# A hybrid bidirectional encoder layer on 8 cores: last-stage slots laid over the tokens, recurrence steps at other units, token loads issued by ScalarE into four slots

## The chip, the cores and the metric

The kernel runs on the eight cores of one Trainium2 chip. Each core owns 64 of the 512 tokens (SEQ // 8) and works alone: there is no exchange between cores. The metric is device microseconds of the slowest core. TensorE has a granted clock of 1.2 or 2.4 GHz; in the rows 1.00 is 2.4 GHz.

## The reference, cut to what matters

```python
u = rmsnorm(h, pre_g)                      # h: 512 tokens x 4096
proj = u @ w_in                            # one projection, columns split among the mixers
q_att, k_att, v_att, x_lru, q_mem, z_att, z_lru, z_mem = jnp.split(proj, idx, axis=-1)
y_att = windowed_gqa_sink(rope(q_att), rope(k_att), v_att, sink)       # +-128 tokens, 16 heads, 4 kv heads
xc = centred_depthwise_conv(x_lru, conv_w, conv_b)                     # width 4, 1024 channels
y_lru = rglru(xc, forward) + rglru(xc, backward)                       # gates, decay a, scan over all 512 tokens
y_mem = memory_cross_attention(q_mem, mem, mem_g, w_mem_kv)            # 256 memory tokens, 4 heads
y = concat([rmsnorm(y_att) * silu(z_att), rmsnorm(y_lru) * silu(z_lru), rmsnorm(y_mem) * silu(z_mem)])
out = h + rmsnorm(y @ w_out, post_g)
```

A core needs the recurrence inputs for all 512 tokens (a scan runs over the whole sequence), keys and values for 320 tokens (its own and 128 at each side), and everything else for its own 64.

## The kernel before, in words

The work is a list ORDER of 480 units, each of them matrix products with two 128-row tiles of one weight block. A **light** unit ("L", job, pair) multiplies the core's own 64 tokens with a block 512 columns wide; its weights are used as they were loaded, in float32 (L638, and L613 or L627 for a few jobs). A **heavy** unit ("H", block, pair) produces projected channels for 512 tokens (blocks 0 and 1, x of the recurrence) or 320 tokens (block 2 the keys, block 3 the values). For it, ScalarE splits off a high part of weights and tokens (`split` L845, `x_high` L854 or L860), VectorE the low part (L1102; L1112 or L1123), and TensorE does three products per tile (L657, L658, L659).

Units follow a written order: stage A, units 0 to 63, has block 0 with the first three jobs; stage B, units 64 to 191, block 1 (14 light units, then 2 heavy ones, eight times); stage C, units 192 to 255, block 2; stage D, units 256 to 319, block 3 (both: 6 light, 2 heavy, eight times); stage E, units 320 to 447, light units with the memory attention between them; the last stage F, units 448 to 479, light units of w_out. Each unit adds one to the semaphore `unit_done`.

Every engine walks the same list of units, and beside unit u does what a table puts there: LRU_R_AT and LRU_I_AT say behind which units TensorE does the two gate products of a recurrence tile (L688), LRU_AT and LRU_E_AT where ScalarE and VectorE do the rest of that tile (convolution L1231 and L1236, tanh L939 and L956, decay L947, square L951, root L959, scans L1263 and L1265, sum L1268). YLRU_AT turns the finished recurrence output (L696), GATE_LRU_AT and GATE_STEPS place the five steps of its norm and gate: square L1039, sum L814, root L1042, product L1326, turning back L820, packing L1334. An engine works strictly in this order.

Loads are all issued by SyncE (SP), in the order LOADS, sorted by `load_turn`: a load stands so many units ahead of its use. Each waits first until the slot that it overwrites is free (`unit_done`), and whatever stands behind it in the list waits as well. Slots: three for heavy weights (raw_h, 512 KB), seven for light weights (raw_l) and eight more in stages A and B (raw_more). From unit 320 on a load is 1 MB (a quad, two units), and has three wide slots made of raw_l pairs and five further ones (last_x, last_a, last_h), which lie over buffers of the heavy units and of the tokens and are free behind unit 319. The eight slots together hold 8 MB. Tokens of stage A come through three slots x_raw; `x_load` waits until ScalarE and VectorE have done with the pair three before (L531 is the wait on VectorE's, L532 on ScalarE's part), and stands on SP among the weights.

Of the kernel before, what the change touches and what calls it, by code (L numbers as in the profile page):

```python
# [136 lines left out]
XR, X_RAW = 2, 3  # L137
# [5 lines left out]
def load_turn(u):  # L143
# [4 lines left out]
    if u > HEAVY_UNITS[-1]:  # L148
        return u - min(2 * (QR + QR_MORE), SHORT_AHEAD + (u - HEAVY_UNITS[-1]) // 4)
# [7 lines left out]
LOADS = sorted(HEAVY_UNITS + LIGHT_LOADS, key=load_turn)  # L157
# [7 lines left out]
def ring_of_lights():  # L165
# [4 lines left out]
    for u in LIGHT_LOADS:  # L170
        if u < HEAVY_UNITS[-1]:
            s = min(range(LR + LR_MORE if u < C_AT else LR), key=lambda i: (last[i], i))
        else:
            if wide is None:
                wide = [max(last[2 * q], last[2 * q + 1]) for q in range(QR)] + [heavy_end(H_V)] * QR_MORE
                last.update({LR + LR_MORE + q: w for q, w in enumerate(wide)})
# [6 lines left out]
def heavy_end(h):  # L183
    return UNIT_OF["H", h, PAIRS - 1]


LIGHT_SLOT, LIGHT_BEFORE = ring_of_lights()


def job_end(j):  # L190
    return UNIT_OF["L", j, job_pairs(j) - 1]
# [49 lines left out]
GATE_STEPS = ((1, 2, 3, 5, 7), (1, 2, 3, 5, 7), (1, 2, 2, 3, 4))  # L241
FIN_AT = X_FREE + 6


def hymba(nc, xT, memT, params, rope_kc, rope_ks, w_in, w_mk, w_mv, w_out, lru_w, band, ident_c, pairsum_c, x_own,
          post_c, out):
    ctx = ExitStack()
    with ctx:
# [114 lines left out]
        T = Region(xa_at, xb_at)  # L363
# [73 lines left out]
        def light_room(load):  # L437
# [4 lines left out]
            return raw_l[:, 2 * q:2 * q + 2, :, :].rearrange("p a k c -> p (a k) c") if q < QR else raw_last[q - QR]  # L442
# [83 lines left out]
        def _(sp):  # L526
            def x_load(p):
                if p >= X_RAW:
                    sp.wait_ge(x_lod, p - X_RAW + 1)
                    sp.wait_ge(x_kept, 2 * (p - X_RAW + 1))  # L530
                    sp.wait_ge(x_rest, 2 * (p - X_RAW + 1))  # L531
                    sp.wait_ge(x_squared, p - X_RAW + 1)  # L532
                sp.dma_start(x_raw[:, p % X_RAW, :, :], xT[p]).then_inc(x_in[p % X_RAW], 16)
# [1055 lines left out]
```

## Time and profile before

| | us |
|---|---|
| median of 2 runs | 869.8 (869.03 to 870.57) |
| the profiled execution, its own time | 871.46 |
| its span, on the slowest core (core 3) | 869.6 |
| TensorE busy | 807.4 (93%) |
| VectorE, ScalarE busy | 357.9, 328.6 |
| bytes moved by one core | 270.70 MB, mean 311 GB/s |

The page is read from the top: busy time of each engine, the same in 40 slices of the span with the share of busy DMA engines and the GB/s below, then the chain of work that ended last. A busy share is a mean over stages with different limits, so the rows below are by stage.

### The profile page before, as it was taken

What the parts mean: (1) busy time and instruction counts of PE and PEld (TensorE: products, weight loads), DVE (VectorE), ACT (ScalarE), POOL (GpSimd) and SP (SyncE); (2) the same over time, 40 slices, a digit from 0 to 9 for tenths busy, and PEclk for the clock granted to TensorE, in tenths of its full rate; (3) what the DMA queues carried; (4) which work ended last, traced back from release to release, by engine and by line L of the source; (5) the groups of instructions that cost most, each with busy time, mean ns of one, the idle gap of its engine ahead of it and who ended that gap; (6) DMA issues with size and microseconds to landing.
All of it is one profiled execution on the core that took longest, in us unless ns stands there. A gap on an engine that the chain in (4) does not pass through costs nothing.

```text
span 869.6 us, 10268 instructions; the slowest of 8 cores (858.7 to 869.6 us)
## 1 busy us (share of the span) xinstructions
PE 807.4 (93%) x3952; PEld 473.7 (54%) x3952; DVE 357.9 (41%) x611; ACT 328.6 (38%) x532; POOL 107.7 (12%) x92
## 2 busy tenths in 40 slices
PE   4899998999999999999989899999999999999854
PEld 2566555555554555575755667566654446555211
DVE  2374432623536343466777754354221121111312
ACT  3445434533254534427687543345321111111211
POOL 1243422100000000000333344000000000000010
PEclk9999999999999999999999999999999999999999
DMA  8999999999999999899999989997999999999995
GB/s 255 337 312 324 309 275 314 330 326 327 325 334 324 338 325 331 280 312 331 317 328 313 292 227 261 302 302 246 319 340 318 339 341 337 334 329 343 336 341 177
DMA packets 63793, 270.70 MB, mean 311 GB/s; under 512 B 7104, under 2 KB 7680, under 8 KB 53248
## 3 DMA queue, kind: packets, MB, share of 16 engines
q1 hardware_dynamic: 62448, 267.79, 95.6%
q10 hardware_dynamic: 1296, 2.25, 0.9%
q8 instruction: 32, 0.52, 0.2%
q14 instruction: 17, 0.14, 0.1%
HBM read 268.96 MB, written 1.05 MB: 310 GB/s over the span
## 4 chain that ended last, share of the span: by engine, by line
PE 63%; DMA 19%; DVE 8%; ACT 6%; issue 2%; SPq 1%; DVEq 0%; ACTq 0%
PE light L638 16%; DMA raw_h<-w_in 11%; DMA raw_l<-w_out 8%; PE heavy L657 8%; PE heavy L659 7%; PE heavy L658 7%; PE heavy L638 6%; PE side L765 3%; PE side L733 3%; PE light L613 3%; PE side L688 2%; DVE w_lo L1102 2%; ACT w_hi L845 2%; PE side L753 1%; PE side L723 1%
## 5 line engine op out<-in xcount | busy, mean ns | idle before, releaser
L657 PE MATMUL heavy<-x_hl,w_hi 128*128 128x512 f32 (+1 forms) x512 | 188.6, 368 | 16.9 <-DVE w_lo L1102 16.9
L658 PE MATMUL heavy<-x_hl,w_hi 128*128 128x512 f32 (+1 forms) x512 | 181.4, 354 | 0.0
L659 PE MATMUL heavy<-x_hl,w_lo 128*128 128x512 f32 (+1 forms) x512 | 181.3, 354 | 0.0
L638 PE MATMUL light<-raw_l,xa 128*64 128x512 f32 x536 | 124.2, 604 | 11.2 <-DMA raw_l<-w_in 11.1
L657 PEld LDWEIGHTS heavy<-x_hl,w_hi 128*128 128x128 f32 x512 | 97.8, 191 | 57.7 <-DVE w_lo L1102 31.4
L1102 DVE TENSOR_TENSOR w_lo<-raw_h,w_hi 128x1024 fp32r<-128x1024 f32 x64 | 81.8, 1278 | 61.6 <-ACT w_hi L845 60.1
L658 PEld LDWEIGHTS heavy<-x_hl,w_hi 128*128 128x128 f32 x512 | 98.1, 192 | 11.1 <-issue 1.0
L659 PEld LDWEIGHTS heavy<-x_hl,w_lo 128*128 128x128 f32 x512 | 97.8, 191 | 10.8
L845 ACT CAST w_hi<-raw_h 128x1024 fp32r<-128x1024 f32 x64 | 66.8, 1043 | 86.5 <-DMA raw_h<-w_in 86.5
L638 PEld LDWEIGHTS light<-raw_l,xa 128*64 128x64 f32 x536 | 36.4, 138 | 85.3 <-issue 70.9
L638 PE MATMUL light<-raw_more,xa 128*64 128x512 f32 x296 | 67.5, 595 | 0.0
L1123 DVE TENSOR_TENSOR x_hl<-xa,x_hl 128x640 fp32r<-128x640 f32 x48 | 40.7, 847 | 39.1 <-ACT x_hl L860 38.8
L1112 DVE SCALAR_TENSOR_TENSOR x_hl<-x_raw,par,x_hl 128x512 fp32r<-128x512 f32 x32 | 29.0, 947 | 45.2 <-ACT x_hl L854 45.0
L1428 POOL TENSOR_TENSOR o_pk<-o_pk,post_pk 128x256 f32<-128x256 f32 x8 | 5.8, 723 | 324.1 <-ACT zt_a L1049 324.1
L638 PEld LDWEIGHTS light<-raw_more,xa 128*64 128x64 f32 x296 | 20.5, 137 | 42.1 <-issue 42.1
L860 ACT CAST x_hl<-xa 128x640 fp32r<-128x640 f32 x48 | 34.5, 718 | 15.1 <-PE heavy L659 15.0
L1378 DVE TENSOR_TENSOR rv<-side,par 128x512 f32<-128x512 f32 x16 | 11.1, 692 | 67.3 <-PE side L765 67.3
L1435 POOL TENSOR_TENSOR x_acc<-x_acc,x_sq 128x512 f32<-128x512 f32 x15 | 25.8, 1718 | 94.0 <-ACT x_sq L874 94.0
L998 ACT COPY mrow<-side 128x512 f32<-128x512 f32 x16 | 9.4, 587 | 67.8 <-PE side L753 67.8
L956 ACT ACTIVATE l_r<-side,tiny 128x512 f32<-128x512 f32 x16 | 10.6, 686 | 61.0 <-PE side L688 51.8
L1351 DVE TENSOR_TENSOR mk_T<-side,par 128x512 f32<-128x512 f32 x16 | 11.1, 692 | 54.2 <-PE side L723 54.2
L1468 POOL TENSOR_TENSOR m_acc<-m_sq 128x256 f32<-128x256 f32 x1 | 1.2, 1229 | 253.0 <-ACT m_sq L880 253.0
(265 smaller groups left out, 1016.9 us busy)
## 6 DMA issues: line engine op xcount, KB each, us to landing
raw_l<-w_in SPq DMA_DIRECT2D x141, 512.0 KB, 11.8
raw_more<-w_in SPq DMA_DIRECT2D x83, 512.0 KB, 14.8
raw_h<-w_in SPq DMA_DIRECT2D x64, 512.0 KB, 11.6
raw_l<-w_out SPq DMA_DIRECT2D x18, 1024.0 KB, 14.7
raw_l<-w_out SPq DMA_DIRECT2D x32, 512.0 KB, 12.2
last_a<-w_out SPq DMA_DIRECT2D x14, 1024.0 KB, 15.9
last_x<-w_out SPq DMA_DIRECT2D x11, 1024.0 KB, 16.1
x_raw<-xT SPq DMA_DIRECT2D x16, 512.0 KB, 11.6
```

The source lines that it names most:

```text
L613: mm = pe.matmul(bank[e * OWN:(e + 1) * OWN, c], rv[:, (2 * p + kk) % R_RING, head * OWN:(head + 1) * OWN], w[:, kk, c], start=start and k ...
L638: mm = pe.matmul(bank[kk * OWN:(kk + 1) * OWN, :], own, w[:, kk, :], start=start, stop=stop)
L657: pe.matmul(acc, wh, u_hi, start=start, stop=False)
L658: pe.matmul(acc, wh, u_lo, start=False, stop=False)
L659: mm = pe.matmul(acc, wl, u_hi, start=False, stop=stop)
L733: mm = pe.matmul(S[0][:, pair * N_MEM:(pair + 1) * N_MEM], mk_T[:, m % 2, c, :], m_raw[:, 4 * cb + c, :], start=(m == 0 and c == 0), stop= ...
L765: mm = pe.matmul(o, mrow[:, r % 2, 2 * kk + t, :], pmT[:, t, :, :], start=(kk == 0 and t == 0), stop=(t == 1), skip_group_check=True)
L845: act.copy(w_hi[:, n % HR, :, :], raw_h[:, n % HR, :, :]).then_inc(hi_ready, 1)
L860: ins = act.copy(hi[:, :, 0:KEYS], xa[:, 2 * p:2 * p + 2, :])
L1102: dve.tensor_tensor(w_lo[:, n % HR, :, :], raw_h[:, n % HR, :, :], f32(w_hi[:, n % HR, :, :]), ALU.subtract)\
L1112: ins = dve.scalar_tensor_tensor(lo[:, kk, :], raw[:, kk, :], column("pre", 2 * p + kk), f32(hi[:, kk, :]), ALU.mult, ALU.subtract)
L1123: ins = dve.tensor_tensor(lo[:, :, 0:KEYS], xa[:, 2 * p:2 * p + 2, :], f32(hi[:, :, 0:KEYS]), ALU.subtract)
```

## The change

It does five things. (1) The five further wide slots become `raw_q`, laid over the tokens xa. Slot q covers the tokens of pairs up to QR_AFTER[q] = 3, 6, 9, 12, 15, and is free once block 3's heavy unit of that pair and the light units that read the tokens are done. (2) `load_turn` of a quad whose slot is free before unit 319 is the unit right behind the one that frees it, so four quads move ahead among the loads of stage D. (3) The recurrence's two products stand behind neighbouring heavy units in stage B, and at other heavy units in stage C; what hangs on them moves along. (4) The recurrence gate starts a unit later (265 for 264), and its turning and packing come at steps 6 and 8 for 5 and 7, behind unit 271 instead of 269. (5) `x_load` goes to ScalarE: three pairs at the start, then pair n + 3 behind the split of heavy unit n; the ring has four slots. Of the rest, the small buffers of the last stage move from xa to the heavy units' room, and the loads of x_own and post_c follow the quad of unit 334 instead of that of unit 326.

```diff
-XR, X_RAW = 2, 3
+QR_AFTER = [((q + 1) * 4 * BW - 1) // KEYS // 2 for q in range(QR_MORE)]
+XR, X_RAW = 2, 4
...
     if u > HEAVY_UNITS[-1]:
+        if LIGHT_BEFORE[u] < HEAVY_UNITS[-1]:
+            return LIGHT_BEFORE[u] + 1
         return u - min(2 * (QR + QR_MORE), SHORT_AHEAD + (u - HEAVY_UNITS[-1]) // 4)
...
-wide = [max(last[2 * q], last[2 * q + 1]) for q in range(QR)] + [heavy_end(H_V)] * QR_MORE
+wide = [max(last[2 * q], last[2 * q + 1]) for q in range(QR)] + [max(UNIT_OF["H", H_V, p], job_end(J_OL - 1)) for p in QR_AFTER]
...
-LRU_R_AT = ([UNIT_OF["H", H_LRU + 1, 4 * t + 1] for t in range(4)] + [UNIT_OF["H", H_K, 3 * t + 3] for t in range(4)])
-LRU_I_AT = ([UNIT_OF["H", H_LRU + 1, 4 * t + 3] for t in range(4)] + [UNIT_OF["H", H_K, 3 * t + 4] for t in range(4)])
+LRU_R_AT = ([UNIT_OF["H", H_LRU + 1, 4 * t] for t in range(4)] + [UNIT_OF["H", H_K, p] for p in (1, 4, 8, 12)])
+LRU_I_AT = ([UNIT_OF["H", H_LRU + 1, 4 * t + 1] for t in range(4)] + [UNIT_OF["H", H_K, p] for p in (2, 5, 9, 13)])
...
-YLRU_AT = LRU_E_AT[-1] + 9
+YLRU_AT = LRU_E_AT[-1] + 10
...
-GATE_STEPS = ((1, 2, 3, 5, 7), (1, 2, 3, 5, 7), (1, 2, 2, 3, 4))
-FIN_AT = X_FREE + 6
+GATE_STEPS = ((1, 2, 3, 6, 8), (1, 2, 3, 5, 7), (1, 2, 2, 3, 4))
+FIN_AT = next(u for u in LOADS if load_turn(u) >= X_FREE)
...
+        raw_q = Region(xa_at, xb_at)("raw_q", [P, QR_MORE, 4, BW])
...
-        T = Region(xa_at, xb_at)
+        T = Region(h_at, hl_end)
...
-                if u == HEAVY_UNITS[0]:
-                    x_load(0)
-                if ORDER[u][0:2] == ("L", 0) and ORDER[u][2]:
-                    x_load(ORDER[u][2])
...
+            x_load(0)
             act.dma_start(par[:, :], params).then_inc(par_in, 16)
+            for p in range(1, X_RAW - 1):
+                x_load(p)
...
                     if n < PAIRS:
                         x_square(n)
+                        if n + X_RAW - 1 < PAIRS:
+                            x_load(n + X_RAW - 1)
```

The recurrence's units before were R 79, 111, 143, 175, 207, 222, 231, 246 and I 95, 127, 159, 191, 214, 223, 238, 247; they are R 78, 110, 142, 174, 199, 214, 230, 246 and I 79, 111, 143, 175, 206, 215, 231, 247.

SyncE's list of loads in stage A, from the load of token pair 12 on; the two L539 rows are the heavy weights of pairs 11 and 12. Before:

```order
L533 DMA x_raw<-xT 128x1024
L558 DMA raw_l<-w_in 128x1024
L558 DMA raw_more<-w_in 128x1024 x2
L533 DMA x_raw<-xT 128x1024
L558 DMA raw_more<-w_in 128x1024
L539 DMA raw_h<-w_in 128x1024
L558 DMA raw_more<-w_in 128x1024
L539 DMA raw_h<-w_in 128x1024
L558 DMA raw_more<-w_in 128x1024
L533 DMA x_raw<-xT 128x1024
L558 DMA raw_more<-w_in 128x1024 x3
L533 DMA x_raw<-xT 128x1024
```

The same place of the change (`load_heavy` is L532 there, `load_light` L551), the L532 rows being the heavy weights of pairs 10, 11, 12 and 13:

```order
L532 DMA raw_h<-w_in 128x1024
L551 DMA raw_l<-w_in 128x1024 x3
L551 DMA raw_more<-w_in 128x1024 x3
L532 DMA raw_h<-w_in 128x1024
L551 DMA raw_more<-w_in 128x1024
L532 DMA raw_h<-w_in 128x1024
L551 DMA raw_more<-w_in 128x1024 x4
L551 DMA raw_l<-w_in 128x1024 x2
L532 DMA raw_h<-w_in 128x1024
```

No token load (L533 before) stands between weights any more.

SyncE's list in stage D, from the load of heavy pair 6 of block 3 on. Before:

```order
L539 DMA raw_h<-w_in 128x1024
L558 DMA raw_l<-w_out 128x1024 x5
L539 DMA raw_h<-w_in 128x1024
L558 DMA raw_l<-w_out 128x1024
L539 DMA raw_h<-w_in 128x1024
L558 DMA raw_l<-w_out 128x1024 x5
L539 DMA raw_h<-w_in 128x1024
```

The change:

```order
L532 DMA raw_h<-w_in 128x1024
L551 DMA raw_l<-w_out 128x1024 x4
L551 DMA raw_q<-w_mk 128x2048
L551 DMA raw_l<-w_out 128x1024
L532 DMA raw_h<-w_in 128x1024
L551 DMA raw_l<-w_out 128x1024
L532 DMA raw_h<-w_in 128x1024
L551 DMA raw_l<-w_out 128x1024 x5
L551 DMA raw_q<-w_mk 128x2048
L532 DMA raw_h<-w_in 128x1024
```

A quad of twice the size stands between the half-size loads, here and twice more; they are the quads of units 320, 322, 324 and 326.

ScalarE in stage C, recurrence tile 6 (L939, L947 and L951 are its gate, decay and square; L860 and L845 split tokens and weights for the next two heavy units). Before:

```order
L939 ACT_TABLE_LOAD
L939 ACTIVATE l_r<-side,tiny 128x512 x2
L947 ACTIVATE l_a<-l_r,cdec 128x512 x2
L880 ACTIVATE m_sq<-m_raw 128x512
L860 CAST x_hl<-xa 128x2x320
L845 CAST w_hi<-raw_h 128x1024
L947 ACTIVATE l_r<-l_r,cdec 128x512 x2
L951 ACTIVATE l_n<-l_a 128x1024
L860 CAST x_hl<-xa 128x2x320
L845 CAST w_hi<-raw_h 128x1024
```

The change, the same tile:

```order
L939 ACT_TABLE_LOAD
L939 ACTIVATE l_r<-side,tiny 128x512 x2
L947 ACTIVATE l_a<-l_r,cdec 128x512 x2
L880 ACTIVATE m_sq<-m_raw 128x512
L947 ACTIVATE l_r<-l_r,cdec 128x512 x2
L951 ACTIVATE l_n<-l_a 128x1024
L860 CAST x_hl<-xa 128x2x320
L845 CAST w_hi<-raw_h 128x1024
L860 CAST x_hl<-xa 128x2x320
L845 CAST w_hi<-raw_h 128x1024
```

The last decay and the square of this tile now come ahead of both pairs of casts, which stand together.

## Rows read from the trace of the kernel before

**Rows 1.** Spans of all cores: core, span, mean granted clock.
```profile
core 0: 865.8 us, clock 0.986
core 3: 869.6 us, clock 0.990
core 5: 858.7 us, clock 0.989
```
**Rows 2.** Core 3 by stage: window and length, busy us and counts, clock, DMA share, GB/s.
```profile
0.00:164.00 164.00, 142.62 (x584) 88.32 (x586) 68.45 (x119) 72.06 (x107) 49.63 (x37) 0.97 0.97 306
164.00:365.00 201.00, 200.39 (x872) 109.52 (x868) 88.49 (x153) 77.21 (x110) 0.00 (x0) 1.00 0.99 325
365.00:487.00 122.00, 116.55 (x619) 75.61 (x620) 83.78 (x115) 79.32 (x104) 29.27 (x25) 1.00 1.00 317
487.00:606.00 119.00, 112.11 (x637) 77.84 (x635) 60.37 (x115) 51.49 (x102) 22.99 (x22) 0.99 0.92 269
606.00:815.00 209.00, 205.62 (x1113) 113.66 (x1111) 43.40 (x81) 39.05 (x81) 0.00 (x0) 1.00 1.00 332
```
**Rows 3.** Chain that ended last, in the last stage: start, duration, what.
```profile
813.98 20.86 DMA raw_l<-w_out
...
836.86 22.05 DMA raw_l<-w_out
```
**Rows 4.** Core 3, finer windows with the dips, columns as in rows 2.
```profile
100.00:120.00 20.00, 19.33 (x77) 12.44 (x77) 6.11 (x10) 9.26 (x15) 7.05 (x6) 0.91 0.90 279
120.00:140.00 20.00, 17.09 (x72) 10.73 (x71) 6.98 (x10) 8.63 (x14) 6.49 (x5) 0.96 0.98 292
360.00:380.00 20.00, 19.33 (x100) 12.47 (x100) 13.33 (x24) 9.25 (x11) 0.00 (x0) 1.00 0.90 268
510.00:520.00 10.00, 10.00 (x58) 9.52 (x58) 3.98 (x9) 2.52 (x5) 2.14 (x1) 0.83 0.80 195
590.00:600.00 10.00, 10.00 (x56) 5.89 (x55) 6.13 (x13) 5.88 (x13) 0.00 (x0) 1.00 0.55 200
```
**Rows 5.** Waits of SyncE's queue, 0 to 165 us: total us, times, longest.
```profile
SPq L532 <- ACT x_sq L874: 26.5, 5, 8.0
SPq L531 <- DVE xb L1116: 26.2, 10, 5.1
```
**Rows 6.** SyncE's issues in order of time: start, duration, what.
```profile
89.94 1.09 SPq L558 DMA_DIRECT2D raw_l<-w_in  x2
99.49 0.33 SPq L533 DMA_DIRECT2D x_raw<-xT  x1
...
107.50 0.67 SPq L558 DMA_DIRECT2D raw_more<-w_in  x1
118.50 0.33 SPq L533 DMA_DIRECT2D x_raw<-xT  x1
```
**Rows 7.** Chain that ended last, stage A, heavy pair 13.
```profile
125.17 10.87 DMA raw_h<-w_in
136.06 1.05 ACT w_hi L845
137.14 1.24 DVE w_lo L1102
138.42 0.79 PE heavy L657
```
**Rows 8.** DMA issues from 0 to 165 us: count, size, median us to landing.
```profile
raw_h<-w_in SPq DMA_DIRECT2D x18, 512.0 KB, 13.6
x_raw<-xT SPq DMA_DIRECT2D x16, 512.0 KB, 11.6
l_w<-lru_w ACTq DMA_DIRECT2D x1, 256.0 KB, 7.6
```
**Rows 9.** TensorE's wait in stage C, timeline, idle before in brackets.
```profile
447.09 0.42 PE L657 MATMUL heavy<-x_hl,w_hi 128*128 128x320 f32 x1 [2.97 <-DVE w_lo L1102]
```
**Rows 10.** TensorE's waits from 485 to 530 us: total us, times, longest.
```profile
PE side L696 <- DVE yT_lru L1268: 2.0, 1, 2.0
PE side L820 <- DVE y_rows_l L1326: 2.0, 1, 2.0
```
**Rows 11.** DMA issues from 536 to 596 us, as rows 8.
```profile
raw_l<-w_out SPq DMA_DIRECT2D x21, 512.0 KB, 13.2
raw_l<-w_mk SPq DMA_DIRECT2D x1, 1024.0 KB, 6.7
```
**Rows 12.** DMA issues from 596 to 700 us, as rows 8.
```profile
last_x<-w_out SPq DMA_DIRECT2D x4, 1024.0 KB, 11.9
```

More of the change, by code:

```diff
@@ L156 @@
 LIGHT_LAST = {LOAD_OF[u]: u for u in LIGHT_UNITS}
-LOADS = sorted(HEAVY_UNITS + LIGHT_LOADS, key=load_turn)
 SPLITS, KEEPS = {}, {}
@@ L184, in heavy_end @@
     return UNIT_OF["H", h, PAIRS - 1]
-LIGHT_SLOT, LIGHT_BEFORE = ring_of_lights()
 def job_end(j):
     return UNIT_OF["L", j, job_pairs(j) - 1]
+LIGHT_SLOT, LIGHT_BEFORE = ring_of_lights()
+LOADS = sorted(HEAVY_UNITS + LIGHT_LOADS, key=load_turn)
 def rows_out(j):
@@ L313, in hymba @@
         t_end = R.now
-        T = Region(t_at, lru_at)
+        T = Region(t_at, t_end)
         x_raw = T("x_raw", [P, X_RAW, 2, SEQ])
-        T = Region(lru_at, t_end)
         x_sq = T("x_sq", [P, 2, SEQ])
@@ L369, in hymba @@
         l_sum = T("l_sum", [P, 2, P])
-        last_a = T("last_a", [P, 2, 4, BW])
-        T = Region(h_at, h_end)
         xo_pk = T("xo_pk", [P, HEADS, P])
         post_pk = T("post_pk", [P, HEADS, P])
-        last_h = T("last_h", [P, 1, 4, BW])
-        last_x = Region(hl_at, hl_end)("last_x", [P, 2, 4, BW])
-        raw_last = [t[:, i, :, :] for t, n in ((last_x, 2), (last_a, 2), (last_h, 1)) for i in range(n)]
         H = [ctx.enter_context(nc.psum_tensor(f"heavy{n}", [P, BW], F32)) for n in range(4)]
@@ L441, in light_room @@
             q = s - LR - LR_MORE
-            return raw_l[:, 2 * q:2 * q + 2, :, :].rearrange("p a k c -> p (a k) c") if q < QR else raw_last[q - QR]
+            return raw_l[:, 2 * q:2 * q + 2, :, :].rearrange("p a k c -> p (a k) c") if q < QR else raw_q[:, q - QR, :, :]
         def raw_light(u):
@@ L526, in _ @@
         def _(sp):
[L527 to L533, printed above, removed]
             def load_heavy(u):
@@ L838, in _, with x_load @@
         def _(act):
+            def x_load(p):
+                if p >= X_RAW:
+                    act.wait_ge(x_lod, p - X_RAW + 1)
+                    act.wait_ge(x_kept, 2 * (p - X_RAW + 1))
+                    act.wait_ge(x_rest, 2 * (p - X_RAW + 1))
+                    act.wait_ge(x_squared, p - X_RAW + 1)
+                act.dma_start(x_raw[:, p % X_RAW, :, :], xT[p]).then_inc(x_in[p % X_RAW], 16)
+            x_load(0)
             act.dma_start(par[:, :], params).then_inc(par_in, 16)
+            for p in range(1, X_RAW - 1):
+                x_load(p)
             def split(n):
```

## The prediction, made before the change was run

> **What bounds the kernel now.** I read the windows by stage first [rows 2], because the busy shares of the page (TensorE 93%) mix stages. The last two columns of each row are the share of busy DMA engines and the rate. Stages B and E run at 325 and 332 GB/s with the DMA engines busy 0.99 and 1.00 of the time, while TensorE is busy 200 of 201 and 206 of 209 us: both are at their limit there. Stage A moves only 306 GB/s, stage C 317, and stage D 269 at a share of 0.92. The chain of waits ends in transfers alone: in the last stage two links of 21 and 22 us are transfers of w_out [rows 3]. So the end is set by when the transfers are through, and a microsecond in which the DMA engines have nothing to do counts, unless TensorE is the one that is late in stage E. The finer windows show where the rate drops [rows 4]: 279 and 292 GB/s at 100 to 140 us, 268 at 360 to 380, 195 at 510 to 520, 200 at 590 to 600. The last one has a share of only 0.55. The waits of SyncE tell why for the first: in stage A it stands 52.7 us in front of token loads (26.5 and 26.2) [rows 5], and everything behind them in its list stands too. From 91 to 99.5 and from 108.2 to 118.5 us it issues nothing at all, and each time what comes next is an x_raw load [rows 6].
>
> **Baseline.** The sum is made against the profiled execution, 871.5 us, of which 869.6 are its span on core 3, the slowest; the fastest core's is 858.7 [rows 1]. The median of the two runs is 869.8, 0.2% lower, so at the end I take off 1.7.
>
> **The change, part by part.**
>
> *Token loads to ScalarE, four slots.* Sixteen issues leave SP and go to ScalarE's stream, at 0.33 us each as SP's rows show them [rows 6], together 5 us on an engine that is busy 72 of 164 us [rows 2]. Its new wait is for VectorE's part of the pair before, which should be through by then; behind it on ScalarE stand the next token and weight splits. I charge nothing for either; were VectorE late, TensorE would wait that much at each heavy pair (rival 4). On SP, 52.7 us of waits go. What they cost is not 52.7, since slots must be free as well. A lower bound is 0. An upper one is the shortfall of the whole stage: 325 - 306 = 19 GB/s over 164 us, 3.1 MB, 9.6 us at 325 GB/s, but part of it is the start, where nothing can be in flight. The two fine rows give (46 + 33) GB/s x 20 us = 1.6 MB, 4.9 us. I take **-5**. TensorE gains with it: a heavy unit starts only 2.4 us after its weights have landed (ScalarE 1.05, VectorE 1.24), and pair 13's, issued at 125.17, held it until 138.4 [rows 7].
>
> On the way to the chip the tokens also change queue. The one load on ScalarE's queue in this stretch, half the size, landed after 7.6 us, those of SP after 11.6 to 13.6 [rows 8], so I expect tokens no later than before. The Trainium skill ("DMA: Bandwidth & Descriptors", "Issuing engines are not separate DMA queues") says that starting transfers from several engines saves only the time that issuing takes. By that this term would be 16 x 0.33 = 5 us of SP's time, which nobody waits for, and the sum would be 5 us smaller; it is the second rival below.
>
> *Recurrence steps.* In stage B the second gate product moves from behind unit 95 to behind 79, and so on: nothing is added, and a group of 16 units is now uneven by one product, against a stock of weights that lies ahead. 0. In stage C, before, ScalarE had the decay and the square of tile 6 between the casts for two heavy units; TensorE stood 2.97 us there [rows 9]. Now each tile has its two gates behind neighbouring heavy units (tile 4 one pair apart), and all tiles are 15 or 16 units apart. The last product of stage B (behind unit 191) leaves the place at which the slots of stage C come free. The dip of 268 GB/s stands at that place: 57 GB/s x 20 us = 1.1 MB, 3.5 us [rows 4]; and the stage as a whole lacks 8 GB/s x 122 us = 1.0 MB, 3.0 us [rows 2], most of it this dip. Bounds: 0, as TensorE's wait frees no byte where the DMA share is 1.00, and -5 with all of the waits. I take **-3**. What is late next is VectorE: tile 4's convolution now comes directly behind the eviction of the four tiles of block 1, in front of the splits for unit 198. Its cost is bounded by 0 and the 2.97 us of the row above; I take 0, since tile 3's tail is gone from the same place.
>
> *Gate of the recurrence.* TensorE waits 2.0 us for the finished recurrence, and 2.0 us for the gated rows [rows 10]; around the second the clock falls to 0.83 of full speed over 10 us (half clock, 1.2 GHz, for a part of it; before it TensorE had stood), and the rate falls to 195 GB/s [rows 4]. The turning now comes behind two heavy units more, which cover it. The consumer, the first light unit of w_out, is unit 276, three units behind the packing at 273. This wait is part of the next term, not counted on its own.
>
> *Quads of stage E in stage D.* Four transfers of 1 MB go in front of loads that stage D itself needs. Stage D ran 269 GB/s at a share of 0.92, so full it is 269 / 0.92 = 292 GB/s: 23 GB/s x 119 us = 2.7 MB more. The quads are 4.2 MB. The missing 1.5 MB are 5 us, by which the stage's own last loads come later. A small part is taken up by what they had in hand. I take **+4** at the end of stage D; the bounds are -5 (everything hidden, loads earlier by half of the idle 9.5 us) and +15 (4.2 MB at the 281 GB/s of a full queue, nothing filled, as the loads of w_out there took 13.2 us to land [rows 11]).
>
> *Stage E.* It begins with four quads there already, but it is paced by TensorE, 206 busy of 209 us, and the eight slots hold no more than before. What can still be gained is the depth of the queue: a quad lands after 11.9 us in the median here [rows 12], where one into an empty queue took 6.7 [rows 11]. These 5 us the transfers can run ahead of TensorE before they find no slot, and in the last stage, where transfers alone count, they come off the end: **-5**, with bounds 0 and -8. The two loads of x_own and post_c move behind another quad: 0.
>
> Sum: -5 - 3 + 4 - 5 = **-9 us**, 871.5 to 862.5, and 860.8 on the scale of the median; I say **861**. The main case, terms each within some 3 us, is 856 to 865: chance **0.53**.
>
> **Rivals.**
> 1. *All gaps close* (0.14). TensorE's waits of stages A, C and D are gone, and stage D reaches 300 GB/s: no push at its end. Then -6 - 5 - 2 - 5 = -18, 852 on the median's scale, between 848 and 856. For it: TensorE stands or runs at half clock in each of the dips. Against it: the DMA share in stage C is 1.00 already.
> 2. *Only the sequencer's time is saved* (0.20). The DMA engines were busy 0.97 of stage A; if the queue was deep enough, SP's standing cost nothing, and the first term is 0. Then -4, 866, between 865 and 870. Against it: the rate of 279 with a share of 0.90 right where SP issued nothing.
> 3. *The quads push the heavy units* (0.10). Stage D is the place, the price is 15 us in front of its own loads. TensorE then waits for raw_h and raw_l there, comes late into stage E, which it paces, and can't catch up. With the first two terms at half, -4 + 15 - 3 = +8, 878; it turns the sign from the point where the push is over 7 us, that is when less than (15 - 7) us x 281 GB/s = 2.2 MB of the quads goes into time that was idle before. Range 870 to 880.
> 4. *The change doesn't do what it says* (0.03): a new wait, of ScalarE in front of a token load or of VectorE at tile 4 (up to the 3 us of the old one at each of several pairs), takes the place of the old ones; 868 to 872.
>
> **How the numbers follow.** The range holds the main case, rival 2, and the upper part of rival 1 (from 851): 851 to 870, some 0.83. A difference under 2%, 17 us, is about what a measurement tells from none here. Faster by more than that (852.4 or less) is the lower half of rival 1: 0.08. Slower by more (over 887) is outside all cases but a tail of rival 3: 0.02. The rest, 0.90, is within 2%.
>
> **What would show it.** Stage A: no SP wait for token loads, rate at 100 to 140 us near 325, stage end (unit 63) some 5 us or more earlier. Stage C: no wait of TensorE for w_lo at its heavy pair 10. Stage D: the window at 590 to 600 full, no wait at the turning of the gated rows, but more waits of TensorE for raw_l and raw_h. Stage E still about 209 us. If instead stage A is as long as before, rival 2 holds; if stage D is over 125 us, rival 3 does. It would be wrong altogether if stage E shortened: then its pace was not TensorE's.

## The result: 1.4% slower

The changed kernel took 883.4 us in the median where the kernel before took 871.2 us on the same chip; the ratio is 1.0139 (95% interval 1.0116 to 1.0163). Run again on a second chip, where the kernel before took 864.2 us, it took 876.8: 1.0153 (1.0128 to 1.0177). The change is under 2%, but both intervals lie clear of 1. The forecast was 861 us, a gain of about 1%, in a range of 851 to 870.

> The changed kernel once more, for a profile beside the partial ones. Theory 1 (VectorE's recurrence steps pile up ahead of two heavy pairs of stage C): TensorE waits 4 us or more at heavy pairs 8 and 12 of block 2, and stage C is about 128 us against 122 before. Theory 2 (the quads push stage D): stage C as before, stage D 125 us or more against 120. Whole kernel about 1.2 to 1.6% over the kernel before in either case.

The rows below are of this second execution, and of the others on the same chip; some later executions had cores at a lower granted clock, and of all executions only those cores whose mean clock was 0.984 or more are read. This gives a second measure, used beside the ratios: the **mean core span**, over all such cores of all executions of a kernel, always taken against the kernel before of the same session. It was 858.6 us for the kernel before (107 cores) and 871.5 for the changed one (32), +12.9; the standard error of such a mean is 0.3 to 0.6 us where 30 cores or more could be read.

The span of core 3 is 865.4 us at a clock of 0.988, that of the slowest core, 5, 876.3 us at 0.985 (against [rows 1]).

Core 3 by stage, A to E, columns as in [rows 2] (window and length; busy us and count of TensorE, its weight loads, VectorE, ScalarE, GpSimd; granted clock; DMA share; GB/s):

```profile
0.00:158.00 158.00, 141.94 (x590) 87.58 (x590) 65.26 (x120) 72.43 (x107) 48.06 (x37) 0.98 0.99 322
158.00:361.00 203.00, 201.95 (x876) 110.01 (x877) 94.11 (x165) 83.23 (x117) 0.00 (x0) 1.00 0.97 321
361.00:489.00 128.00, 118.46 (x612) 79.04 (x610) 76.50 (x105) 73.82 (x98) 27.66 (x26) 0.96 0.91 298
489.00:608.00 119.00, 111.31 (x639) 76.44 (x637) 61.18 (x117) 51.96 (x104) 21.48 (x22) 1.00 0.94 308
608.00:818.00 210.00, 206.62 (x1119) 114.08 (x1117) 43.59 (x79) 37.93 (x77) 0.00 (x0) 1.00 0.92 316
```

Stage A is shorter and runs at 322 GB/s instead of 306. Stage C is 6 us longer at a clock of 0.96. Stage E is as long as before, with the DMA engines busy 0.92 of it instead of 1.00. Core 3 is short in stage D; the mean over the cores is 6 us above it. The lengths used from here on are means over the eight cores, each read from the end of the last matmul of units 63, 191, 255, 319, 447 and 479 in that execution's trace. They are of one execution of each kernel; in the kernels with early quads the cores differ by some 3 us in stage D (standard deviation), so that a mean there is good to about 1 us:

| kernel | A | B | C | D | E | F |
|---|---|---|---|---|---|---|
| before (first chip) | 161.5 | 201.6 | 122.8 | 116.8 | 209.0 | 44.8 |
| changed | 155.6 | 203.4 | 128.0 | 124.7 | 209.5 | 43.0 |
| token loads alone | 154.9 | 201.0 | 122.4 | 115.0 | 209.0 | 42.8 |
| early quads alone | 158.9 | 201.0 | 122.7 | 124.5 | 209.5 | 43.0 |
| change, stage C's recurrence as before | 154.9 | 203.4 | 120.6 | 123.6 | 209.4 | 42.8 |
| change, tails later | 156.2 | 203.4 | 117.3 | 125.3 | 209.2 | 42.1 |
| token loads, quads late | 155.0 | 201.0 | 123.0 | 115.4 | 208.9 | 42.2 |
| repaired parts together | 156.1 | 203.4 | 117.3 | 117.9 | 208.9 | 42.8 |

Of the 2.4 us that stage B has more than with the token loads alone, 1.9 are a gate product that stood behind unit 191, and so in stage C's count, before.

The first row is of another chip than the others. Of the changed kernel there is a trace on that first chip too, with four cores that can be read. Against the kernel before they show stage A 2.3 us shorter (159.2), B 1.8 longer, C 5.2 longer (128.0), D 6.9 longer (123.7), E 0.4 longer and F 0.8 shorter (44.0). So both chips put the loss in stages C and D.

### The profile page after: what moved, and what is told of

It is laid out like the page before. It is cut to its first block, busy times and chain, and to the rows that moved or that the text cites. A ratio compares the mean times of both kernels' runs of the same rounds, so it can differ in the third digit from the quotient of the medians.

```text
span 902.6 us, 10266 instructions; the slowest of 8 cores (870.5 to 902.6 us)
## 1 busy us (share of the span) xinstructions
PE 834.6 (92%) x3952; PEld 487.0 (54%) x3952; DVE 355.0 (39%) x611; ACT 328.9 (36%) x532; POOL 101.6 (11%) x92
## 4 chain that ended last, share of the span: by engine, by line
PE 70%; DMA 17%; DVE 6%; ACT 5%; issue 2%; SPq 1%; DVEq 0%; ACTq 0%
PE light L626 21%; PE heavy L645 9%; PE heavy L646 8%; PE heavy L647 8%; DMA raw_h<-w_in 7%; PE heavy L626 6%; DMA raw_q<-w_out 4%; DMA raw_l<-w_out 4%; PE side L753 3%; PE side L721 3%; PE light L601 3%; PE side L676 2%; DMA raw_l<-w_in 2%; DVE w_lo L1104 2%; PE side L741 1%
## 5 line engine op out<-in xcount | busy, mean ns | idle before, releaser
L645 PE MATMUL heavy<-x_hl,w_hi 128*128 128x512 f32 (+1 forms) x512 | 194.5, 380 | 16.7 <-DVE w_lo L1104 16.6
L646 PE MATMUL heavy<-x_hl,w_hi 128*128 128x512 f32 (+1 forms) x512 | 185.8, 363 | 0.0
L647 PE MATMUL heavy<-x_hl,w_lo 128*128 128x512 f32 (+1 forms) x512 | 185.3, 362 | 0.0
L626 PE MATMUL light<-raw_l,xa 128*64 128x512 f32 x536 | 130.7, 631 | 14.9 <-ACT xa L869 12.6
L645 PEld LDWEIGHTS heavy<-x_hl,w_hi 128*128 128x128 f32 x512 | 101.5, 198 | 58.6 <-DVE w_lo L1104 25.3
L1104 DVE TENSOR_TENSOR w_lo<-raw_h,w_hi 128x1024 fp32r<-128x1024 f32 x64 | 80.7, 1261 | 80.7 <-ACT w_hi L845 79.6
L646 PEld LDWEIGHTS heavy<-x_hl,w_hi 128*128 128x128 f32 x512 | 101.7, 199 | 12.0 <-issue 2.0
L647 PEld LDWEIGHTS heavy<-x_hl,w_lo 128*128 128x128 f32 x512 | 101.4, 198 | 10.9
L845 ACT CAST w_hi<-raw_h 128x1024 fp32r<-128x1024 f32 x64 | 66.8, 1044 | 100.0 <-DMA raw_h<-w_in 100.0
L626 PE MATMUL light<-raw_more,xa 128*64 128x512 f32 x296 | 75.2, 653 | 0.0
L860 ACT CAST x_hl<-xa 128x640 fp32r<-128x640 f32 x48 | 34.5, 719 | 25.4 <-PE heavy L647 25.3
L1114 DVE SCALAR_TENSOR_TENSOR x_hl<-x_raw,par,x_hl 128x512 fp32r<-128x512 f32 x32 | 25.1, 825 | 45.7 <-ACT x_hl L854 45.7
L626 PE MATMUL heavy<-raw_q,y_pk_a 128*64 128x512 f32 x152 | 39.0, 601 | 0.0
L626 PE MATMUL light<-raw_l,y_pk_l 128*64 128x512 f32 x128 | 31.3, 614 | 5.7 <-DMA raw_l<-w_out 5.6
L912 ACT ACTIVATE l_tmp<-light,cols 64x256 f32<-64x256 f32 x22 | 10.3, 470 | 64.4 <-PE light L626 64.0
```

The lines of the kernel that those rows point to most:

```text
L626: mm = pe.matmul(bank[kk * OWN:(kk + 1) * OWN, :], own, w[:, kk, :], start=start, stop=stop)
L645: pe.matmul(acc, wh, u_hi, start=start, stop=False)
L646: pe.matmul(acc, wh, u_lo, start=False, stop=False)
L647: mm = pe.matmul(acc, wl, u_hi, start=False, stop=stop)
L845: act.copy(w_hi[:, n % HR, :, :], raw_h[:, n % HR, :, :]).then_inc(hi_ready, 1)
L860: ins = act.copy(hi[:, :, 0:KEYS], xa[:, 2 * p:2 * p + 2, :])
```

## Experiment 1: one part at a time

**Token loads alone.** The kernel before with `x_load` on ScalarE and four slots. One part of the change is in it besides: the wide slots are already `raw_q` in the tokens' room, but free behind unit 319 only, as before, and the small buffers of the last stage and the loads of x_own and post_c stand where the change puts them. The kernel of early quads has the same rooms, with the old token loads.

```diff
-XR, X_RAW = 2, 3
+XR, X_RAW = 2, 4
...
+                        if n + X_RAW - 1 < PAIRS:
+                            x_load(n + X_RAW - 1)
```

> The kernel before with the token loads on ScalarE's queue and four token slots alone. Theories 1 and 2 alike: stage A 4 to 5 us shorter as in the changed kernel's profile, and most of it kept: ratio 0.994 to 0.997. Theory 3 (a stock of weights is lost and stages B and C give the gain back): stage A shorter, ratio 0.999 to 1.002.

It took 859.98 us, ratio 0.9955 (0.9937 to 0.9972), mean core span -3.4 us. That is the token loads and the new rooms together; stage A, 154.9 us against 158.9 with the old token loads and the same rooms, is theirs alone. The fourth slot and the other issuing engine were not tried one by one. On core 3 the two windows with the dips of [rows 4], 279 and 292 GB/s, are full:

```profile
100.00:120.00 20.00, 19.34 (x85) 12.06 (x85) 8.85 (x14) 9.65 (x14) 7.92 (x5) 1.00 1.00 329
120.00:140.00 20.00, 18.55 (x82) 11.06 (x80) 7.97 (x11) 8.98 (x14) 7.83 (x6) 1.00 0.99 330
```

and in the changed kernel, from 0 to 160 us, SyncE waits for slots of heavy and light weights alone; the waits for ScalarE and VectorE of [rows 5] are gone (columns: total us, times, longest):

```profile
SPq L532 <- PE heavy L647: 86.8, 14, 12.8
SPq L551 <- PE light L626: 21.9, 22, 6.4
```

**Early quads alone.** The kernel before with the slots `raw_q`, the rooms that go with them, and four quads ahead among the loads of stage D; tokens, recurrence and gate as before.

```diff
+        if LIGHT_BEFORE[u] < HEAVY_UNITS[-1]:
+            return LIGHT_BEFORE[u] + 1
```

> The kernel before with the five wide slots over the tokens and the four quads moved ahead alone. Theory 1: stage D 0 to 3 us longer, 2 to 3 us back in the last stage, ratio 0.997 to 1.002. Theory 2: stage D 5 us or more longer, ratio 1.006 or more.

It took 872.27 us, ratio 1.0099 (1.0072 to 1.0126), mean core span +7.7. Stage D is 9.5 us longer than with the token loads alone (the profiled execution of this kernel was 1.6 us above its mean, that of the other 1.6 below; the whole span gives 7.7). TensorE's waits there say how, first with early quads (core 3, 483 to 610 us), then without (477 to 592 us, the kernel of token loads alone):

```profile
PE light L639 <- DMA raw_l<-w_out: 5.7, 7, 2.2
PE side L697 <- DVE yT_lru L1269: 2.0, 1, 2.0
PE side L821 <- DVE y_rows_l L1327: 2.0, 1, 2.0
PE heavy L658 <- DVE w_lo L1103: 0.7, 1, 0.7
```

```profile
PE side L682 <- DVE yT_lru L1268: 2.0, 1, 2.0
PE side L806 <- DVE y_rows_l L1326: 1.7, 1, 1.7
PE heavy L643 <- DVE w_lo L1102: 0.7, 1, 0.7
```

New are seven waits for light weights. The loads of those weights took 15.7 us to land instead of 8.7 (DMA issues in 536 to 596 us with early quads, and in 525 to 582 us without: count, KB, median us to landing; in the profile before it was 13.2 [rows 11], on another chip):

```profile
raw_l<-w_out SPq DMA_DIRECT2D x18, 512.0 KB, 15.7
raw_h<-w_in SPq DMA_DIRECT2D x7, 512.0 KB, 14.7
```

```profile
raw_l<-w_out SPq DMA_DIRECT2D x22, 512.0 KB, 8.7
raw_h<-w_in SPq DMA_DIRECT2D x7, 512.0 KB, 7.0
```

Of the cores looked at, core 3 has the largest difference: on cores 0, 3, 5 and 6 the medians of `raw_l` are 14.3 to 16.0 us with early quads and 8.7 to 12.3 without. In the same two windows core 3 moved 311 GB/s with them and 287 without, so the loads landed later although more was moved. Nor did SyncE stand longer in front of slots that a heavy unit frees, the quads' among them: 60.6 us with early quads, 59.1 without (same stages, with and then without; L559 and L549 are `load_light`, L540 and L530 `load_heavy`):

```profile
SPq L540 <- PE heavy L660: 40.5, 10, 8.2
SPq L559 <- PE heavy L660: 20.1, 4, 7.7
```

```profile
SPq L530 <- PE heavy L645: 51.4, 13, 6.3
SPq L549 <- PE heavy L645: 7.7, 1, 7.7
```

So what delays the weights is what was issued ahead of them. The waits for them are 5.7 us, the stage on this core is 12 us longer. Most of the rest is the clock: about the same number of products keeps TensorE busy 6 us longer (stage D with early quads, then without), and the granted clock is 0.96 instead of 1.00, that is partly 1.2 GHz:

```profile
483.00:610.00 127.00, 116.45 (x637) 78.84 (x635) 60.16 (x117) 51.93 (x106) 22.11 (x21) 0.96 0.92 287
```

```profile
477.00:592.00 115.00, 110.53 (x641) 77.11 (x637) 61.41 (x118) 51.37 (x101) 23.76 (x24) 1.00 0.90 286
```

The clock is below 1.00 in three places:

```profile
500.00:510.00 10.00, 8.02 (x41) 6.17 (x38) 4.35 (x6) 2.16 (x4) 1.37 (x1) 0.83 0.86 252
545.00:555.00 10.00, 7.53 (x31) 4.49 (x32) 0.33 (x1) 1.38 (x2) 0.00 (x0) 0.83 1.00 324
575.00:585.00 10.00, 7.88 (x26) 1.53 (x25) 3.98 (x9) 3.46 (x8) 0.00 (x0) 0.83 0.98 323
```

In the second and third TensorE had just waited 2.2 and 2.0 us for light weights. In the first it had waited 2.0 us for the gated rows, which the kernel without early quads does too (1.7 us, with no fall); so of the 6 us about a third is not the quads' doing. And it isn't so on every core: core 7 kept a clock of 1.00 through stage D with 4.9 us of waits for light weights, and its stage D was still 123.4 us.

The row without early quads also shows what stage D is bound by: TensorE is busy 110.5 us and waits 4.4, that makes the 115, and none of the 4.4 is for a transfer, although the DMA engines stand a tenth of the time.

**Recurrence in stage C as before**, all the rest as changed.

```diff
-LRU_R_AT = (... + [UNIT_OF["H", H_K, p] for p in (1, 4, 8, 12)])
+LRU_R_AT = (... + [UNIT_OF["H", H_K, 3 * t + 3] for t in range(4)])
-LRU_I_AT = (... + [UNIT_OF["H", H_K, p] for p in (2, 5, 9, 13)])
+LRU_I_AT = (... + [UNIT_OF["H", H_K, 3 * t + 4] for t in range(4)])
```

> The changed kernel with the recurrence's units of stage C as they were before (stage B's as in the change). Theory 1: stage C comes back to 122 us or a little less, the kernel gains 6 to 8 us on the changed one and lies within 5 us of the kernel before. Theory 2: at most 2 us are gained.

It took 869.89 us, 1.0079 (1.0049 to 1.0109). Stage C falls from 128.0 to 120.6. The mean core span is 7.7 us below that of the changed kernel. So the parts add up: token loads -3.4, early quads +7.7, new units in stage C +7.7, together 12.0; what is left for stage B and the gate is 12.9 - 12.0 = 0.9 us, with a standard error of 0.9. (The rooms are in the first two, so their cost or gain, if any, is counted twice.)

## Experiment 2: what makes stage C long

TensorE's waits in stage C of the changed kernel (core 3, 361 to 489 us), and the two large ones among them in order of time, with the idle time in brackets:

```profile
PE heavy L645 <- DVE w_lo L1104: 9.5, 3, 5.2
```

```profile
425.30 0.63 PE L645 MATMUL heavy<-x_hl,w_hi 128*128 128x320 f32 x1 [3.40 <-DVE w_lo L1104]
...
460.57 0.63 PE L645 MATMUL heavy<-x_hl,w_hi 128*128 128x320 f32 x1 [5.15 <-DVE w_lo L1104]
```

They are heavy pairs 8 and 12 (units 230 and 246). The wait at pair 10 of [rows 9] is gone as foreseen. VectorE's timeline ahead of the second shows what kept the low part of the weights (L1104):

```profile
449.01 1.23 DVE L1260 TENSOR_TENSOR l_n<-l_n,l_r 128x1024 f32<-128x1024 f32 x1 [1.03 <-ACT l_n L959]
450.16 0.92 DVE L1226 TENSOR_TENSOR l_x<-l_x,par 128x14 f32<-128x14 f32 x4
451.12 0.85 DVE L1233 TENSOR_SCALAR xc<-l_x,par 128x512 f32<-128x512 f32 x1
452.00 0.75 DVE L1238 SCALAR_TENSOR_TENSOR xc<-l_x,par,xc 128x512 f32<-128x512 f32 x1
452.67 1.75 DVE L1265 TENSOR_TENSOR_SCAN l_n<-l_a,l_n 128x512 f32<-128x512 f32 x1
454.34 1.68 DVE L1267 TENSOR_TENSOR_SCAN l_n<-l_a,l_n 128x512 f32<-128x512 f32 x1
456.06 0.56 DVE L1270 TENSOR_TENSOR yT_lru<-l_n 128x64 f32<-128x64 f32 x1
456.55 1.87 DVE L1238 SCALAR_TENSOR_TENSOR xc<-l_x,par,xc 128x512 f32<-128x512 f32 x2
458.45 0.20 DVE L1242 COPY xc<-xc 128x64 f32<-128x64 f32 x1
458.56 0.82 DVE L1125 TENSOR_TENSOR x_hl<-xa,x_hl 128x640 fp32r<-128x640 f32 x1
459.30 1.22 DVE L1104 TENSOR_TENSOR w_lo<-raw_h,w_hi 128x1024 fp32r<-128x1024 f32 x1
```

The tail of tile 6 (L1260, scans L1265 and L1267, sum L1270) and the convolution of tile 7 (L1226 to L1242) stand in one unbroken row of 9.6 us, right in front of the splits. The four instructions of the tail take 5.2 us of it (1.23 + 1.75 + 1.68 + 0.56), which is the length of TensorE's wait. The same row stands at 414 to 423 us with tiles 5 and 6. That VectorE was busy 76.5 of 128 us in this stage tells nothing of it. The reason lies in the tables: with the new units the scans and the sum come at units 225 and 241 (six behind LRU_E_AT, which is 219 and 235 for tiles 5 and 6), the convolution at 224 and 240, the splits at 226 and 242.

**Tails later.** The changed kernel, with the tails alone moved: VectorE's instructions, and the second tanh and the root on ScalarE that belong to them.

```diff
-LRU_E_AT = [max(i, r + 5) for r, i in zip(LRU_R_AT, LRU_I_AT)]
+LRU_E_AT = [max(i, r + 5) + (0, 0, 0, 0, 4, 5, 5, 0)[t] for t, (r, i) in enumerate(zip(LRU_R_AT, LRU_I_AT))]
```

> The changed kernel, with the last part of recurrence tiles 4, 5 and 6 (VectorE's input product, its two scans and sum, ScalarE's second tanh and root) 4, 5 and 5 units later; TensorE's gate products stay at their new units. Theory 1: stage C is 7.4 us longer because VectorE gets the tail of one tile and the convolution of the next directly in front of the splits for heavy pairs 8 and 12. Then stage C falls from 128.0 to 120 to 123 us, TensorE's waits of 5 and 7 us at units 230 and 246 go below 3 us, and the ratio is 1.007 to 1.010 instead of 1.0153. Theory 2: the two products behind neighbouring heavy units (TensorE standing for their PSUM banks or for the heavy banks) cost it; then stage C stays at 127 us or more, ratio 1.015.

(The single waits at the two pairs are 3.4 and 5.2 us above, not the 5 and 7 of this expectation.) On another chip stage C took 117 to 119 us on the four cores of the profiled execution that could be read; on a third none could:

> The kernel of the run late_tails on another chip. Four cores at a clock of 0.99 showed 118 us for stage C there, where the changed kernel has 128. Theory 1 (the tail of one tile and the convolution of the next in front of the splits): ratio 1.003 to 1.008, against 1.0153 for the changed kernel. Theory 2 (TensorE's products at neighbouring units): 1.015.

On the chip of experiment 1:

> The changed kernel with the tails of recurrence tiles 4, 5 and 6 later by 4, 5 and 5 units. Theory 1 (pile on VectorE): ratio 1.003 to 1.008, stage C 118 us. Theory 2 (TensorE's products at neighbouring units): 1.015, stage C 128 us.

Three executions took 864.7, 868.1 and 868.7 us, one of the kernel before took 863.4 (the median against it is 1.0054, without an interval). The mean core span is 3.7 us above the kernel before of that session (860.7 against 857.0), where the changed kernel's was 12.9 above. Stage C is 117.3 us. Its waits on core 3 (358 to 476 us), and the stretch in which tile 7's convolution and the splits of pair 12 now stand on VectorE with no tail between:

```profile
PE heavy L645 <- DVE w_lo L1104: 1.9, 2, 1.0
```

```profile
443.37 2.33 DVE L1238 SCALAR_TENSOR_TENSOR xc<-l_x,par,xc 128x512 f32<-128x512 f32 x3
445.74 0.20 DVE L1242 COPY xc<-xc 128x64 f32<-128x64 f32 x1
445.85 0.82 DVE L1125 TENSOR_TENSOR x_hl<-xa,x_hl 128x640 fp32r<-128x640 f32 x1
446.58 1.22 DVE L1104 TENSOR_TENSOR w_lo<-raw_h,w_hi 128x1024 fp32r<-128x1024 f32 x1
```

The same holds on all eight cores: these waits are 9.1 to 10.6 us in the changed kernel and 1.7 to 4.2 here. TensorE's products stand where the change put them, so they are not the cause; the place of the tails is. The 10.7 us between 128.0 and 117.3 are 7.6 us of waits (9.5 - 1.9) and, for most of the rest, TensorE's clock during and after them: 0.72 at 455 to 465 us of the changed kernel, in a stage that has 1.00 with the tails later.

```profile
455.00:465.00 10.00, 4.85 (x19) 4.43 (x17) 7.28 (x9) 0.61 (x1) 2.10 (x2) 0.72 0.87 287
```

## Experiment 3: amount, place or room of the quads

**Quads late.** Token loads on ScalarE and the slots `raw_q`, free as early as in the change, but without the early turn, so the four quads stand right behind the load of the last heavy pair of stage D. From the kernel of token loads alone it differs only in when the slots come free.

```diff
-        if LIGHT_BEFORE[u] < HEAVY_UNITS[-1]:
-            return LIGHT_BEFORE[u] + 1
```

> The kernel before with the token loads on ScalarE (ratio 0.9955 by itself) and the slots raw_q in the room of the tokens, but the four first quads stand right behind the load of the last heavy pair of stage D, and push nothing. Theory 1, what costs in stage D is the order: four quads ahead of half-size loads that are needed sooner (in the run with only them stage D was 9.5 us longer). Then stage D is 115 us, as in the kernel without them, the window 590 to 600 us is full, and the end comes 0 to 5 us earlier than with the token loads alone: ratio 0.990 to 0.9955. Theory 2, the room itself costs (buffers laid elsewhere, the small buffers of the last stage in the heavy units' room): stage D or E is several us longer with this order too, ratio over 1.000.

The two cores that could be read in its profile have a stage D of 114.8 and 115.9 us, as theory 1 says; a mean core span of 854.4 (8 cores) stands against 855.4 of the kernel before (6), with standard errors of 1.0 and 1.4. Twice more:

> The kernel of the run quads_late on another chip. Two of its cores at a clock of 0.99 needed 849 and 854 us there. Theory 1 (the order in stage D was the harm, not the room): ratio 0.990 to 0.9955. Theory 2 (the room costs too): over 1.000.

Here no core could be read.

> Token loads on ScalarE, slots raw_q, quads behind the last heavy load of stage D. Theory 1 (order, not room): ratio 0.990 to 0.9955. Theory 2 (the room costs): over 1.000.

Three executions took 858.1, 858.1 and 860.0 us; the mean core span is 2.4 us below the kernel before (854.6 against 857.0), that of the token loads alone was 3.4 below. So slots that come free early cost nothing while the order stays. The rooms themselves are in this kernel and in that of the token loads alone, and both lie below the kernel before, with a stage D of 115 us; a cost of several us is ruled out. It was the order: with the token loads and the quads early (the kernel with stage C's recurrence as before) stage D is 123.6 us, with the quads late 115.4. It shows a second thing. The gap at the end of stage D [rows 4: 590 to 600 us, share 0.55] is filled, and the end comes no earlier. Core 3, last 10 us of stage D, and stage E:

```profile
583.00:593.00 10.00, 10.00 (x66) 8.71 (x66) 4.71 (x15) 4.16 (x15) 0.00 (x0) 1.00 1.00 317
```

```profile
593.00:803.00 210.00, 206.62 (x1119) 114.10 (x1117) 43.85 (x81) 38.35 (x79) 0.00 (x0) 1.00 0.96 328
```

What was moved in the gap is missed at no later place, because TensorE paces stage E. In the changed kernel the DMA engines stand for part of the time after the start of stage E (core 3):

```profile
608.00:628.00 20.00, 18.89 (x105) 11.66 (x103) 4.32 (x7) 6.36 (x14) 0.00 (x0) 1.00 0.85 307
628.00:648.00 20.00, 20.00 (x104) 11.36 (x101) 6.05 (x10) 6.39 (x9) 0.00 (x0) 1.00 0.63 210
648.00:668.00 20.00, 20.00 (x96) 9.97 (x94) 2.72 (x4) 1.76 (x3) 0.00 (x0) 1.00 0.76 265
668.00:688.00 20.00, 20.00 (x98) 10.49 (x96) 4.04 (x7) 2.49 (x5) 0.00 (x0) 1.00 0.97 326
```

The eight slots are full and the lead cannot grow; by 688 us it is the usual one, and the last stage begins as ever.

**One early quad** of the four.

```diff
-        if LIGHT_BEFORE[u] < HEAVY_UNITS[-1]:
+        if u == HEAVY_UNITS[-1] + 1:
```

> As the run with the quads behind the last heavy load, but one of them, that of unit 320, at its early place in stage D (behind unit 269), where the changed kernel has four. If each early quad costs the time of its 1 MB, that is 9.5 / 4 = 2.4 us more than the run with none of them, ratio +0.003. If the first megabyte goes into time that was idle before (stage D had 2.7 MB to spare), it costs 0, and the four together cost more than four times the one. If one early quad alone costs 5 us or more, its place is the harm, not the amount.

> The kernel of the run one_quad on another chip: all disturbed there. One early quad, that of unit 320, the others right behind the last heavy load. Each megabyte costs its time: ratio 0.003 over the run with none early. The first one falls into idle time: the same as with none. Its place is the harm: 0.005 or more above.

Neither told anything: four cores could be read in the first (855.5 us, against 855.4 before), none in the second.

> Token loads on ScalarE, slots raw_q, one early quad (unit 320, behind unit 269), the others behind the last heavy load of stage D. On the same chip: none early 859 us, 0.994 to 0.9955; four early and no new token loads 1.0099, stage D 9.5 us longer. If each megabyte costs its time: stage D 117.5 to 118 us, ratio 0.998. If the first falls into idle time: stage D 115.5. If its place is the harm: stage D 120 or more.

Four cores could be read. Their stage D was 117.5, 114.8, 118.0 and 120.1 us, 117.6 in the mean, but the mean core span of the kernel, 854.5 over 18 cores, lies 2.5 us below that of the kernel before on that chip (857.0, only 4 cores, with a standard error of 1.4), where the token loads alone gave 3.4. The stage speaks for a cost of 2.4 us for each megabyte, the span for about none. This stays open; that the place alone is the harm (stage D of 120 us or more) is what neither supports.

**Gate of the recurrence**, with the token loads, nothing else.

```diff
-YLRU_AT = LRU_E_AT[-1] + 9
+YLRU_AT = LRU_E_AT[-1] + 10
-GATE_STEPS = ((1, 2, 3, 5, 7), ...
+GATE_STEPS = ((1, 2, 3, 6, 8), ...
```

> The kernel before with the token loads on ScalarE and the gate of the recurrence as in the change (a unit later, turning and packing at steps 6 and 8), nothing else. Theory 1: TensorE's waits of 2.0 us for the finished recurrence and 2.0 us for the gated rows go, the rate at 510 to 520 us rises, and 1 to 3 us come off: ratio 0.992 to 0.9945 (0.9955 without it). Theory 2: the waits only move to the next unit that needs VectorE, as in the run with all of the change, where TensorE stood 4 to 5 us at unit 262: ratio 0.9955 to 0.998.

Two cores could be read (855.1 us against 855.4), too few. Once more:

> The kernel of the run gate_x (token loads on ScalarE, the gate of the recurrence as in the change) on another chip; all its cores were disturbed there. Theory 1 (the two waits of 2.0 us go and their time is won): stage D 112 to 114 us, ratio 0.992 to 0.9945. Theory 2 (stage D has to wait for its transfers anyway): stage D 115 us, ratio 0.9955, as without it.

Four cores of the profile: stage D 118.1, 116.4, 115.5 and 114.8 us, mean core span 854.3, 2.7 us below the kernel before. The waits of TensorE in stage D on core 6 are 3.9 us where they were 4.4 (the row without quads above):

```profile
PE heavy L643 <- DVE w_lo L1102: 1.7, 1, 1.7
PE side L682 <- DVE yT_lru L1268: 1.2, 1, 1.2
PE side L800 <- ACT zt L1037: 1.0, 1, 1.0
```

The wait for the gated rows [rows 10] is gone and that for the finished recurrence is shorter, but the one for w_lo is longer (1.7 for 0.7) and one for zt is new. The move is worth nothing that can be measured.

## Experiment 4: the repaired parts together

Token loads on ScalarE, the recurrence at its new units with the tails later, quads late, gate as before.

> Parts of the change put together so that each lies where the runs so far make it cheapest: token loads on ScalarE with four slots; the recurrence's products at their new units, with the tails of tiles 4, 5 and 6 later by 4, 5 and 5 units (on undisturbed cores stage C 118 us, against 128 in the changed kernel); the slots raw_q with their quads right behind the last heavy load of stage D (stage D 115 us on undisturbed cores); the gate of the recurrence as before. Stages summed: 155 + 203 + 118 + 115 + 209 + 42 = 842 us to the last unit, where the token loads alone gave 845: ratio 0.991 to 0.9955. If the stages are not independent and stage D gives back what C gained (its loads come earlier, its transfers are no fewer), the ratio is that of the token loads alone, 0.9955, or above.

Four cores could be read, 852.3 us in the mean with a standard error of 1.9, and none of the kernel before. Once more:

> The kernel of the run best. Two cores at a clock of 0.99 needed 847 to 856 us there, where the kernel with the token loads alone has 852 to 855. If the repaired parts add up: ratio 0.990 to 0.9945. If stage D gives back what stage C gained: 0.9945 to 0.998.

Three executions took 857.8, 859.6 and 861.4 us, the mean core span is 2.8 us below the kernel before; with the token loads alone the median was 860.0 and the span 3.4 below. The two are not told apart. Stage C is 5.1 us shorter than there, B is 2.4 longer (1.9 of it the product moved), D 2.9 and A 1.2. In stage D the wait for the finished recurrence grew from 2.0 to 3.3 us on core 3; the rest of the 2.9 is not explained. So 3 us, stage C's true gain without the moved product, were gone again by the end of stage D. Whether the neighbouring products of stage B take a part of them stays open: a kernel with them at their old units would have come to a standstill, its engines waiting for each other, and gave no time. The best found is 0.45% below the kernel before, and the token loads (with the new rooms) give all of it.

## Why the prediction was wrong, step by step

- **Token loads, -5: right in kind, 3.4 to 4 in size.** Stage A is 4.0 us shorter than with the old loads on the same chip (154.9 against 158.9), the end 3.4 to 4 us earlier. What SyncE's standing cost was well read from the two fine windows [rows 4], and the tokens on ScalarE's queue came in time. By the rule of the Trainium skill that the prediction cited ("DMA: Bandwidth & Descriptors", "Issuing engines are not separate DMA queues") 5 us of issuing would have been saved, and nothing at the end. The trace shows the other kind of gain: not issuing was saved, but the waits that stood in front of other loads.
- **Recurrence in stage C, -3: the step that failed most** (+7.4 in the stage, +7.7 in the whole). "What is late next is VectorE" was right, but it was looked for at tile 4, priced at 0, and bounded by the 2.97 us of the old wait. The order of instructions on VectorE ahead of pairs 8 and 12 would have shown a row of thirteen instructions in front of the splits. Only ScalarE's order there was looked at. With the tails elsewhere the stage gains the foreseen 3 us (122.4 - 1.9 - 117.3 = 3.2), but in another way: TensorE's waits for w_lo in stage C of core 3 are 5.6 us with the token loads alone and 1.9 with the tails later, whereas the prediction took its 3 us from missing bytes and priced these waits at 0 as its lower bound. That the number agrees is in part luck, and with the other parts repaired the 3 us don't reach the end.
- **Stage B, 0: right**, within 1 us.
- **Early quads in stage D, +4: mis-sized, +7.7 in the whole span, +9.5 in the stage against the token loads alone.** 2.7 MB of the 4.2 were taken to go into idle time, because the DMA share was 0.92. But the DMA engines of core 3 stood nearly as long with the quads (0.08 of 127 us, 10 us) as without (0.10 of 115, 11.5 us), those of core 7 6 us for 10: at 300 GB/s some 0.4 to 1.3 MB went into idle time (an estimate from these shares). The rest stood in front of what TensorE wanted next. The condition that rival 3 named (a push of over 7 us, stage D near 125 us) is what came, at a price of 8 to 9.5 and not 15; its chance of 0.10 was too small. A price left out was the clock: on core 3 it cost up to 6 us beside 5.7 us of waits, on core 7 nothing.
- **Stage E, -5: wrong, 0.** The prediction saw that stage E is paced by TensorE and that the slots hold no more than before. From there the lead of the transfers cannot grow, and the queue's depth is worth nothing. The last stage is 42.8 us without the early quads and 43.0 with them; on the first chip E and F together are 0.4 us shorter than before.
- **Gate, counted in stage D:** the wait went, others came, 0 to 0.5 us.
- **The opening statement**, that a microsecond without transfers counts, is borne out in stage A alone. In stages B to E TensorE is the one that is late (busy 110.5 and waiting 4.4 of 115 us in stage D of the kernel with token loads), and filling the DMA gap at its end gained nothing. The rows said so: in that gap, 590 to 600 us, TensorE is busy all of the 10 us at a clock of 1.00 [rows 4], so rival 1's words that it stands or runs at half clock in each dip don't fit this one.

The sum of the prediction in whole spans, as measured: -3.4 (token loads) + 7.7 (stage C) + 7.7 (early quads, with stage E and the end) = +12.0, and +12.9 came. The forecast had -5, -3 and 4 - 5 = -1 for the same three.

## What to carry to other kernels

A low DMA share in a stage is a gain only if the engine that ends the stage waits for transfers there; list its waits first, and if none is for a transfer, leave the gap. When steps are moved by a table, read the new order on every engine in front of each consumer, not only on the one the move was meant to help: a dozen short instructions in a row are a wait, whatever the busy share says. A load moved ahead costs what it pushes, and with a fixed number of slots the lead it buys ends as soon as they are full.

## What the runs showed of the hardware

A wait of 2 us of TensorE can cost clock as well as time, and need not. With early quads, core 3 had three waits of 2.0 to 2.2 us in stage D with the clock at 0.83 in the 10 us around each, and 6 us more busy time in the stage at a granted clock of 0.96. In stage C of the changed kernel 7.6 us of waits came with 2.4 us more busy time (118.5 us against 116.1). But with the token loads alone core 3 waited 3.4 us at heavy pair 10, and the 10 us around it are at 1.00:

```profile
434.00:444.00 10.00, 6.56 (x35) 4.66 (x32) 6.07 (x7) 8.40 (x13) 3.28 (x4) 1.00 1.02 343
```

What decides between the two is not shown.

The median landing of half a megabyte in stage D went from 8.7 to 15.7 us on core 3 with the quads in front (from 8.7 to 12.3 us to 14.3 to 16.0 us over four cores), while the rate in the same windows went up, from 287 to 311 GB/s. Here the time that a load took to land told how much was issued ahead of it, not how fast the engines moved.
